# Experts' results by way of DRAM and an indirect gather, 88 slots in place of 96, and the first expert's loads moved ahead of the routing

## The chip, the cores and the metric

The kernel runs on one core of a Trainium2 chip. The metric is the device time of one execution in microseconds (us). It is hand-written engine by engine: TensorE (PE), VectorE (DVE), ScalarE (ACT), GpSimd (POOL) and the DMA queues of SP, ACT and POOL meet at semaphores only.

## The reference, cut to what matters

288 frames (256 of a prompt, 32 of running streams) of 1024 columns, all in fp32, go through two layers. Layer 0 mixes them (gated linear attention and RWKV-7) and has a dense SwiGLU. Layer 1 mixes them by retention and ends with a mixture of experts: each frame goes to two of eight.

```python
probs = softmax(h @ router);  top_p, top_i = top_k(probs, 2)
gates = sum(one_hot(top_i, 8) * (top_p / sum(top_p))[..., None], axis=-2)
for e in range(8):                     # w1, w3: 1024 x 2816, w2: 2816 x 1024
    out += gates[..., e:e+1] * ((silu(h @ w1[e]) * (h @ w3[e])) @ w2[e])
x = x + out;  y = rmsnorm(x, norm_final)
```

Run on its own inputs, the reference sends 77, 69, 77, 56, 73, 69, 70 and 85 frames to the eight experts.

## The kernel before

Activations lie transposed: `xT` (the residual) and `hT` (the normed input) hold the 1024 columns as 8 blocks `k` of 128 partitions by 288 frames. Frames on partitions come in three `GROUPS` of 128, 128 and 32. PSUM is one tile `ps` of 8 banks of 512 fp32 columns. One fp32 matmul of the program is two MATMUL instructions in the trace, each with its own LDWEIGHTS; a transpose is one. A `Tally` counts a semaphore: `made` raises it behind an instruction, `next` makes an engine wait for the next count. All engines run their own list in order.

Layer 0 and the retention stream weights through `ring`, 3 slots of 1 MB, filled by SP's queue. In the output projection of layer 0 (four units `W_OUT` of two blocks) DVE adds each block to `xT` (`abo_added`), and the dense SwiGLU follows. POOL's queue stores states, waits in order and does nothing else.

The routing follows retention: a norm (L503), the router's product (L902), transposes of `hT` to frames (L908), which ACT copies to `htok` (L1262), the softmax and top-2 on DVE, counts by products (L913 to L916). The products place each frame of an expert into one of `CAP` = 96 slots; `rounds` says how often all experts must be run so that every frame has a slot (once where no expert has more than `CAP` frames). Then PE spreads the last norm's weights over partitions by a product (L921), ACT copies them (L1265), and PE gathers the first expert's frames: `gather()` multiplies `htok` by a 0/1 matrix `take_f` (L930), 96 instructions.

The expert loop, one turn per expert, streams 33 loads of 1 MB (128 partitions x 2048 fp32) through `xring`, 11 slots. SP starts them when `slot_free` has its first 11 counts (made behind the router's product of group 0, which is the last work on memory under `xring`), the retention states are stored and `rounds_known` is there; after that a load goes out as PE gives a slot back. In a turn PE does:

- the up products `h @ w1`, `h @ w3` in six column blocks `j` (L966): the stationary operand is 64 columns of the weights, the moving one `hx`, the expert's frames (`CAP` columns), on the two halves of the array in turn; ACT takes silu, DVE multiplies into `gx_`
- between them `scatter(k)` (L937), two blocks after each of j = 1 to 4: the expert before's result `yx` times its gates (`giveT`), 288 columns, which DVE adds to `xT` (L1748)
- the next `giveT` as a product with the identity (L976), and the gather for the next expert (L930)
- the down product (L985, L987): the stationary operand is 32 slots of `gx_`, the moving one 512 columns of weights, four products side by side; ACT and DVE put it into `yx`, 96 slots by 1024 (L1291 to L1294, L1774)

After the last turn the eight scatters run alone, each followed by a DVE add and by transposes of `xT` to frames (L998); then ACT squares, DVE sums, ACT takes roots, DVE scales, and three stores end the kernel (L1297 to L1305, L1782 to L1792).

Of the kernel before, what the change touches and what calls it, by code (L numbers as in the profile page):

```python
# [14 lines left out]
ACT = mybir.ActivationFunctionType  # L15
# [4 lines left out]
P = 128  # L20
# [14 lines left out]
CAP = 96  # L35
# [68 lines left out]
class Tally:  # L104
# [50 lines left out]
    frames_tok final_dmas final_weights x_taken x_added x_out x_give x_h x_read x_y x_ready roots in_const  # L155
    eps_set lora_raw lora_shifted act_chain gate_log gate_sums gate_exps decay_sums decay_exps gla_root gla_og
    rw_kroot rw_yis rw_centred shifts_out ret_centred ret_buffer logits_centred logits_exp x_silu final_squares
    final_sums final_out dve_chain places_moved stored x_shift
# [15 lines left out]
X_PER = dict(x_give=1, x_taken=1, x_h=1, x_read=6, slot_free=33, x_y=1, x_shift=1, x_added=8, x_out=8, x_silu=6)  # L174
# [4 lines left out]
def program(nc, a, o):  # L179

    with ExitStack() as ctx:
# [137 lines left out]
        rounds = sb("rounds", [1, 1], X, I32)  # L319
# [4 lines left out]
        gx_ = sb("gx_", [P, KF, CAP], X)  # L324
        xsil = sb("xsil", [P, 2, 4 * CAP], X)
        yx = sb("yx", [CAP, D], X)
        yq = sb("yq", [CAP, 512], X)
# [4 lines left out]
        FINAL_BANKS = (0, 2, 6)  # L332
        LENT = (6, 7, 3)

# [8 lines left out]
        def count_rounds(eng):  # L343

            return eng.value_load(rounds[0:1, 0:1], min_val=1, max_val=-(-T // CAP))
# [7 lines left out]
        def _(sp):  # L353
# [87 lines left out]
            sp.wait_ge(sem["ret_stored"], 32 * 4)  # L441
            sp.wait_ge(sem["rounds_known"], 1)
            with sp.Fori(0, count_rounds(sp)) as r:
                with sp.Fori(0, NEXP) as e:
                    turn = r * NEXP + e
                    for k in range(33):
                        sp.wait_ge(sem["slot_free"], turn * 33 + (k + 1))
                        if k < 20:
                            w = X3 if k % 4 >= 2 else X1
                            kh, c0 = 4 * (k % 2), 512 * (k // 4)  # L450
                            dst = xring[:, k % RINGX, :].rearrange("p (k n) -> p k n", k=4)
                            src = w[bass.ds(e, 1), :, kh:kh + 4, c0:c0 + 512][0]
                        elif k < 22:
                            w = X3 if k % 2 else X1
                            dst = xring[:, k % RINGX, :].rearrange("p (k n) -> p k n", k=KD)
                            src = w[bass.ds(e, 1), :, :, 2560:2816][0]
                        else:
                            dst = xring[:, k % RINGX, :].rearrange("p (k n) -> p k n", k=2)
                            src = X2[bass.ds(e, 1), :, 2 * (k - 22):2 * (k - 22) + 2, :][0]
                        sp.dma_start(dst, src).then_inc(x_arrived[k % RINGX], 16)  # L460
# [5 lines left out]
        def _(pe):  # L466
# [477 lines left out]
            with pe.Fori(0, n_rounds) as r:  # L944
                with nc.Fori(0, NEXP, engines=[mybir.EngineType.PE], hint_back_edge=True) as e:
# [8 lines left out]
                    for j, (ks, width) in enumerate(X_UP):  # L954
# [898 lines left out]
```

## Time and profile before

| | |
|---|---|
| median of 3 runs (lowest to highest) | 2003.76 us (1999.17 to 2008.06) |
| the profiled execution | 2004.32 us, of which 2002.8 us are the span |
| PE, DVE, ACT, POOL busy | 92%, 19%, 12%, 1% of the span |
| DMA | 377.15 MB, mean 188 GB/s over the span |

The span runs from the first to the last instruction of the trace. A busy share says that an engine had an instruction in work, not that it ran at its best. Instructions of PE overlap, so that a duration is longer than the distance of two starts. The granted clock of PE is given as a share of 2.4 GHz.

### The profile page before, as it was taken

How to read it: one execution, taken by the hardware profiler on the slowest of the kernel's cores; microseconds unless marked ns; L12 is line 12 of the kernel's file. 1: busy time of each engine (PE TensorE's matmuls, PEld its weight loads, DVE VectorE, ACT ScalarE, POOL GpSimd, SP SyncE). 2: the span in 40 equal slices, each digit the busy share in tenths (PEclk: the TensorE clock that was granted, in tenths of full speed). 3: DMA queues.
4: the chain of work that ended last, by engine and by line, in shares of the span. 5: the costliest groups of instructions: out<-in, count | busy, mean ns of one | idle time of the engine just before them, and what ended most of it. 6: DMA issues, size and time to landing. Idle time of an engine off the chain costs nothing.

```text
span 2002.8 us, 43354 instructions
## 1 busy us (share of the span) xinstructions
PE 1836.0 (92%) x19395; PEld 1407.9 (70%) x19395; DVE 378.0 (19%) x919; ACT 243.9 (12%) x510; POOL 13.1 (1%) x22
## 2 busy tenths in 40 slices
PE   6786887878899998999998989999999999999997
PEld 3565765666677776777776678595959595959682
DVE  1324545332100001121221121010101010101002
ACT  2412120110100000111121010101010100000001
POOL 0000000000000000000000000000000000000000
PEclk9887986877999998989997979999999999999998
DMA  4131110101344343333332159999999999998990
GB/s 130 32 79 47 33 32 0 63 1 53 105 132 141 105 136 126 126 116 116 115 119 70 63 207 407 400 359 342 366 344 358 349 348 357 339 363 334 369 327 25
DMA packets 223922, 377.15 MB, mean 188 GB/s; under 512 B 9136, under 2 KB 111063, under 8 KB 223640
## 3 DMA queue, kind: packets, MB, share of 16 engines
q1 hardware_dynamic: 218086, 364.21, 51.4%
q0 software_dynamic: 1984, 6.83, 0.9%
q10 hardware_dynamic: 3698, 3.68, 0.6%
q8 instruction: 143, 2.34, 0.4%
q14 instruction: 11, 0.09, 0.0%
HBM read 368.78 MB, written 5.91 MB: 187 GB/s over the span
## 4 chain that ended last, share of the span: by engine, by line
PE 89%; DVE 6%; ACT 2%; issue 2%; DMA 0%; DVEq 0%; SPq 0%; ACTq 0%
PE ps L484 29%; PE ps L966 24%; PE ps L985 11%; PE ps L791 4%; PE ps L937 2%; PE ps L930 2%; PE ps L503 1%; PE ps L728 1%; PE ps L671 1%; PE ps L724 1%; PE ps L656 1%; PE ps L658 1%; PE ps L870 1%; PE ps L866 1%; PE ps L587 1%
## 5 line engine op out<-in xcount | busy, mean ns | idle before, releaser
L484 PE MATMUL ps<-hT,ring 128*128 128x288 f32 x1888 | 486.7, 420 | 39.2 <-ACT gx L1094 10.9
L966 PEld LDWEIGHTS ps<-hx,xring 128*64 128x64 f32 x11264 | 468.9, 137 | 35.5 <-issue 35.0
L966 PE MATMUL ps<-hx,xring 128*64 128x96 f32 x11264 | 481.2, 247 | 12.2 <-issue 10.5
L484 PEld LDWEIGHTS ps<-hT,ring 128*128 128x128 f32 x1888 | 369.8, 197 | 147.3 <-issue 37.7
L985 PE MATMUL ps<-xring,gx_ 128*32 128x512 f32 x1584 | 228.2, 592 | 0.0
L987 PE MATMUL ps<-xring,gx_ 128*32 128x512 f32 x528 | 228.1, 592 | 0.0
L985 PEld LDWEIGHTS ps<-xring,gx_ 128*32 128x32 f32 x1584 | 64.3, 110 | 154.1 <-issue 153.2
L1328 DVE TENSOR_TENSOR gx_<-xsil,ps 128x384 f32<-128x384 f32 (+1 forms) x48 | 25.0, 521 | 437.6 <-PE ps L966 437.6
L791 PE MATMUL ps<-gT,ring 128*128 (+1 forms) x352 | 85.6, 406 | 0.7 <-DVE gT L1328 0.7
L791 PEld LDWEIGHTS ps<-gT,ring 128*128 128x128 f32 x352 | 66.8, 190 | 19.5 <-DVE gT L1328 1.1
L1284 ACT ACTIVATE xsil<-ps 128x384 f32<-128x384 f32 (+1 forms) x48 | 22.3, 465 | 458.5 <-PE ps L966 458.5
L1328 DVE TENSOR_TENSOR xT<-ps,xT 128x288 f32<-128x288 f32 x96 | 43.0, 456 | 169.0 <-PE ps L791 84.2
L484 PE MATMUL ps<-yR,ring 128*128 128x288 f32 x256 | 66.4, 423 | 6.8 <-DVE yR L1328 6.8
L484 PEld LDWEIGHTS ps<-yR,ring 128*128 128x128 f32 x256 | 50.8, 200 | 21.8 <-DVE yR L1328 7.3
L1328 DVE TENSOR_TENSOR yx<-ps,yq 96x512 f32<-96x512 f32 x8 | 5.5, 687 | 285.2 <-ACT yq L1293 285.2
L987 PEld LDWEIGHTS ps<-xring,gx_ 128*32 128x32 f32 x528 | 57.4, 110 | 0.0
L937 PE MATMUL ps<-giveT,yx 96*128 96x288 f32 x144 | 46.0, 441 | 3.3 <-DVE yx L1328 3.3
L930 PE MATMUL ps<-take_f,htok 128*64 128x96 f32 x864 | 40.7, 256 | 2.5 <-issue 2.5
L930 PEld LDWEIGHTS ps<-take_f,htok 128*64 128x64 f32 x864 | 38.6, 143 | 4.7 <-issue 4.2
L1328 DVE TENSOR_TENSOR gT<-fsil,ps 128x288 f32 (+1 forms) x22 | 10.0, 454 | 158.7 <-PE ps L484 158.7
L724 PE MATMUL ps<-rst,rmt 128*128 128x128 f32 x64 | 19.7, 412 | 20.2 <-DVE rst L1331 20.2
L484 PE MATMUL ps<-yT,ring 128*128 128x288 f32 x128 | 32.9, 421 | 3.9 <-DVE epsb L1577 3.9
(352 smaller groups left out, 1378.8 us busy)
## 6 DMA issues: line engine op xcount, KB each, us to landing
xring<-in_moe_w SPq DMA_DIRECT2D x264, 1024.0 KB, 7.1
ring<-in_ret_w_in SPq DMA_DIRECT2D x24, 1024.0 KB, 5.1
ring<-in_ffn_w SPq DMA_DIRECT2D x22, 1024.0 KB, 5.3
ring<-in_ab_w_in SPq DMA_DIRECT2D x24, 512.0 KB, 3.8
ring<-in_ffn_w SPq DMA_DIRECT2D x22, 512.0 KB, 3.5
ring<-in_ret_w_out SPq DMA_DIRECT2D x8, 1024.0 KB, 5.0
ring<-in_ab_w_out SPq DMA_DIRECT2D x4, 1024.0 KB, 5.1
out<-rS POOLq DMA_DIRECT2D x8, 512.0 KB, 3.6
```

Source lines behind the costliest of these rows:

```text
L484: ins = nc.tensor.matmul(out, w[:, k, c0:c0 + m], rhs[:, k, :], start=start and k == 0, stop=stop and k == ks - 1)
L503: ins = nc.tensor.matmul(ps[:, 7, 0:T], K("ones"), yT[:, k, :], start=k == 0, stop=k == KD - 1)
L587: ins = nc.tensor.matmul(ps[:, b, cc * C:(cc + 1) * C], gst[r, slot, :], gf[r, 2, cc * C:(cc + 1) * C], start=False, stop=c == n // C - 1, ...
L724: t["rw_step"].made(nc.tensor.matmul(ps[:, 2 if c == 8 else 0, 0:P], rmt[:, c, :], rst[:, c if c < 8 else 9, :], start=True, stop=True))
L791: ins = nc.tensor.matmul(ps[:, 4 - 4 * half + n, 0:T], w[:, x, n * P:(n + 1) * P], gT[:, k + x, :], start=first and x == 0, stop=last and ...
L930: ins = nc.tensor.matmul(ps[m:m + 64, 4 + k // 4, (k % 4) * CAP:(k % 4 + 1) * CAP], htok[:, g, k * P + m:k * P + m + 64], take_f[:, g, :], ...
L937: t["x_out"].made(nc.tensor.matmul(ps[:, 4 + k % 2, 0:T], yx[:, k * P:(k + 1) * P], giveT[:, :], start=True, stop=True))
L966: ins = nc.tensor.matmul(ps[m:m + 64, 2 * (j % 2) + x, c * CAP:(c + 1) * CAP], w[:, k, c * P + m:c * P + m + 64], hx[:, kh + k, :], start= ...
L985: ins = nc.tensor.matmul(ps[m:m + 32, 6 + c, :], gx_[:, 2 * j + x, m:m + 32], w[:, x, 512 * c:512 * c + 512], start=j == 0 and x == 0, sto ...
L987: ins = nc.tensor.matmul(ps[CAP:P, LENT[g], :], gx_[:, 2 * j + 1, 32 * g:32 * g + 32], w[:, 1, 0:512], start=j == 0, stop=j == 10)
L1284: t["x_silu"].made(A(xsil[:, j % 2, 0:n], ps[:, 2 * (j % 2), 0:n], ACT.Silu))
L1328: return v.tensor_tensor(out, x, y, op)
```

## The change

`CAP` becomes 88; the down product keeps 96 rows (`TILES`), the last 8 of `gx_` zero. The scatters leave the loop. Instead ACT stores each expert's `yx` to a block of rows in DRAM (`y_rows`) in the next turn. POOL fills all 33 blocks with zeros during layer 0's output projection, and in the last turn gathers for each frame its two rows by indirect DMA into the memory of `ring`, weighs them, and adds them to `xtok`, the residual on frames, which PE and ACT make during the routing by 24 transposes and three copies. DVE works out the rows' numbers. The last expert's result is never in `y_rows` (those rows are zero); it goes by product with `giveT`, made once, after the loop, and DVE adds it to `xtok`. SP issues the first 11 loads before it waits for `rounds_known`.

```diff
-CAP = 96
+CAP = 88
+TILES = 96
+MAX_ROUNDS = -(-T // CAP)
+ZEROED = 16 * (6 + 1 + NEXP * MAX_ROUNDS)
...
-        giveT = sb("giveT", [CAP, T], X)
...
+        giveT = hT[0:CAP, KD - 1, :]
...
+        FINAL_BANKS = (4, 1, 6)
...
+        ygat = ring[:, :, :].rearrange("p g (j n) -> p g j n", j=2)
...
             sp.wait_ge(sem["slot_free"], RINGX)
             sp.wait_ge(sem["ret_stored"], 32 * 4)
+            def expert_weights(e, turn, slots):
+                for k in slots:
+                    if k != 22:
+                        sp.wait_ge(sem["slot_free"], turn * 33 + (k + (2 if k == 21 else 1)))
...
+                    sp.dma_start(dst, src).then_inc(x_arrived[k % RINGX], 16)
+            first, rest = range(RINGX), range(RINGX, 33)
+            expert_weights(0, 0, first)
             sp.wait_ge(sem["rounds_known"], 1)
...
+            last = sp.value_load(rounds[0:1, 1:2], min_val=NEXP - 1, max_val=MAX_ROUNDS * NEXP - 1)
+            with sp.Fori(0, last) as turn:
+                expert_weights(sp.snap(turn % NEXP), turn, rest)
+                expert_weights(sp.snap((turn + 1) % NEXP), turn + 1, first)
+            expert_weights(NEXP - 1, last, rest)
...
             t["frames_tok"].next(pe)
+            for g, (g0, n) in enumerate(GROUPS):
+                for k in range(KD):
+                    ins = nc.tensor.transpose(ps[0:n, 1 + 2 * g + k // 4, (k % 4) * P:(k % 4 + 1) * P], xT[:, k, g0:g0 + n], K("ident"))
+            t["x_turned"].made(ins)
             pe.wait_ge(sem["final_dmas"], 16)
+            pe.wait_ge(sem["x_copied"], KD + 1)
...
-            pe.wait_ge(sem["x_copied"], KD + 1)
+            pe.wait_ge(sem["x_copied"], KD + 2)
...
-            def scatter(k):
-                if k >= 2:
-                    t["x_added"].next(pe)
-                t["x_out"].made(nc.tensor.matmul(ps[:, 4 + k % 2, 0:T], yx[:, k * P:(k + 1) * P], giveT[:, :], start=True, stop=True))
...
-                        if 1 <= j <= 4:
-                            scatter(2 * j - 2)
-                            scatter(2 * j - 1)
-                    t["x_added"].next(pe, 2)
                     t["x_read"].next(pe)
                     t["x_give"].next(pe)
-                    for g, (g0, n) in enumerate(GROUPS):
-                        ins = nc.tensor.matmul(ps[0:CAP, 0, g0:g0 + n], give_f[:, g, :], K("ident", 0, n), start=True, stop=True)
...
+            for g, (g0, n) in enumerate(GROUPS):
+                ins = nc.tensor.matmul(ps[0:CAP, 0, g0:g0 + n], give_f[:, g, :], K("ident", 0, n), start=True, stop=True)
+            t["x_turned"].made(ins)
             t["x_y"].next(pe)
...
-            for k in range(KD):
-                scatter(k)
-                if k >= 2:
-                    turn_x(k - 2)
-            t["x_added"].next(pe, 2)
-            turn_x(KD - 2)
-            t["x_turned"].made(turn_x(KD - 1))
+            pe.wait_ge(sem["x_copied"], KD + 3)
+            for g, (g0, n) in enumerate(GROUPS):
+                for c in range(2):
+                    ins = nc.tensor.matmul(ps[0:n, FINAL_BANKS[g] + c, :], giveT[:, g0:g0 + n], yx[:, 512 * c:512 * c + 512], start=True, stop=True)
+                t["x_out"].made(ins)
...
+            t["x_turned"].next(act)
+            for g, (g0, n) in enumerate(GROUPS):
+                ins = A(xtok[0:n, g, :], ps[0:n, 1 + 2 * g:3 + 2 * g, :].rearrange("p a n -> p (a n)"), ACT.Copy)
+            t["x_copied"].made(ins)
...
+                    t["x_y"].next(act)
+                    act.dma_start(Y_ROWS[bass.ds(turn, 1)][0], yx[:, :]).then_inc(sem["y_stored"], 16)
...
-                    A(giveT[:, :], ps[0:CAP, 0, 0:T], ACT.Copy)
                     keep_frames()
+                    act.wait_ge(sem["y_stored"], turn * 16 + 16)
+                    act.wait_ge(sem["stored"], ZEROED)
...
+            t["x_copied"].made(A(giveT[:, :], ps[0:CAP, 0, 0:T], ACT.Copy))
+            for g, (g0, n) in enumerate(GROUPS):
+                t["x_ready"].next(act)
+                t["final_squares"].made(A(xtok[0:n, g, :], htok[0:n, g, :], ACT.Square, accum_out=small[0:n, g:g + 1]))
...
-            def add(k):
-                t["x_out"].next(dve)
-                t["x_added"].made(tt(xT[:, k, :], ps[:, 4 + k % 2, 0:T], xT[:, k, :], ALU.add))
...
-            t["x_y"].made(v.memset(giveT[:, :], 0.0))
+            for g, (g0, n) in enumerate(GROUPS):
+                for j in range(2):
+                    v.tensor_scalar(share[0:n, g, j:j + 1], top[0:n, g, j:j + 1], small[0:n, 12 + g:13 + g], None, ALU.mult)
+                    ins = stt(seat[0:n, g, j, :], K("cols", 0, NEXP)[0:n], topf[0:n, g, j:j + 1], place[0:n, g, 0:NEXP], ALU.is_equal, ALU.mult)
+            link(ins)
+            for g, (g0, n) in enumerate(GROUPS):
...
+            for g, (g0, n) in enumerate(GROUPS):
+                ins = v.tensor_scalar(row[0:n, g, :], line[0:n, g, 2:4], float(CAP), None, ALU.add)
+            v.memset(gx_[:, :, CAP:TILES], 0.0)
+            t["x_y"].made(v.memset(yx[:, :], 0.0))
...
-                        if 1 <= j <= 4:
-                            add(2 * j - 2)
-                            add(2 * j - 1)
                     t["slot_free"].k += 11
                     t["x_shift"].next(dve)
-                    t["x_y"].made(tt(yx[:, 0:512], ps[0:CAP, 6, :], yq[:, :], ALU.add))
+                    dve.wait_ge(sem["y_stored"], turn * 16 + 16)
+                    t["x_y"].made(tt(yx[:, 0:512], ps[0:CAP, 6, :], yq[0:CAP, :], ALU.add))
...
-            for k in range(KD):
-                add(k)
...
+            dve.wait_ge(sem["y_summed"], 14)
+            for g, (g0, n) in enumerate(GROUPS):
+                t["x_out"].next(dve)
+                t["x_ready"].made(tt(htok[0:n, g, :], ps[0:n, FINAL_BANKS[g]:FINAL_BANKS[g] + 2, :].rearrange("p a n -> p (a n)"), xtok[0:n, g, :], ALU.add))
...
-                x = ps[0:n, FINAL_BANKS[g]:FINAL_BANKS[g] + 2, :].rearrange("p a n -> p (a n)")
-                t["final_out"].made(stt(htok[0:n, g, :], x, small[0:n, 6 + g:7 + g], final_w[0:n], ALU.mult, ALU.mult))
+                t["final_out"].made(stt(htok[0:n, g, :], htok[0:n, g, :], small[0:n, 6 + g:7 + g], final_w[0:n], ALU.mult, ALU.mult))
...
+            pool.wait_ge(sem["abo_added"], 1)
+            nc.gpsimd.memset(yx[:, :], 0.0).then_inc(sem["y_summed"], 1)
+            pool.wait_ge(sem["y_summed"], 1)
+            with pool.Fori(0, 1 + NEXP * MAX_ROUNDS) as i:
+                pool.dma_start(Y_ROWS[bass.ds(i, 1)][0], yx[:, :]).then_inc(sem["stored"], 16)
+            pool.wait_ge(sem["stored"], ZEROED)
...
-            pool.wait_ge(sem["stored"], 16 * 6)
             pool.wait_ge(sem["ret_stored"], 32 * 4)
+            pool.wait_ge(sem["rounds_known"], 1)
+            pool.wait_ge(sem["x_y"], 1)
+            n_rounds = count_rounds(pool)
+            pool.wait_ge(sem["y_stored"], n_rounds * (16 * NEXP))
+            pool.sem_inc(sem["y_summed"], 1)
+            pool.wait_ge(sem["y_summed"], 2)
+            for j in range(2):
+                for g, (g0, n) in enumerate(GROUPS):
+                    pool.indirect_dma_start(ygat[0:n, g, j, :], None, y_rows[:, :], bass.IndirectOffsetOnAxis(ap=row[0:n, g, j:j + 1], axis=0)).then_inc(sem["stored"], 16)
+            pool.wait_ge(sem["stored"], ZEROED + 16 * 6)
+            for j in range(2):
+                for g, (g0, n) in enumerate(GROUPS):
+                    nc.gpsimd.tensor_scalar(ygat[0:n, g, j, :], ygat[0:n, g, j, :], share[0:n, g, j:j + 1], None, ALU.mult).then_inc(sem["y_summed"], 1)
+            pool.wait_ge(sem["y_summed"], 8)
+            for g, (g0, n) in enumerate(GROUPS):
+                nc.gpsimd.tensor_tensor(ygat[0:n, g, 0, :], ygat[0:n, g, 0, :], ygat[0:n, g, 1, :], ALU.add).then_inc(sem["y_summed"], 1)
+            pool.wait_ge(sem["y_summed"], 11)
+            for g, (g0, n) in enumerate(GROUPS):
+                nc.gpsimd.tensor_tensor(xtok[0:n, g, :], xtok[0:n, g, :], ygat[0:n, g, 0, :], ALU.add).then_inc(sem["y_summed"], 1)
```

## Rows read from the trace of the kernel before

**Rows 1.** Windows: stretch, its us, busy us of each engine, clock, DMA share, GB/s.
```profile
1183.90:1979.50 795.60, 783.11 (x14320) 596.12 (x14320) 70.29 (x164) 58.47 (x109) 0.00 (x0) 1.00 0.94 347
1979.50:2002.80 23.30, 8.66 (x40) 6.12 (x40) 12.11 (x21) 7.17 (x11) 0.00 (x0) 0.73 0.14 51
1152.00:1183.90 31.90, 26.03 (x192) 22.33 (x192) 13.50 (x79) 6.41 (x10) 0.00 (x0) 0.63 0.27 99
```

**Rows 2.** PE's groups by form: instruction, tiles, stationary, moving, count | busy, mean ns | idle.
```profile
L966 PE MATMUL ps<-hx,xring 128*64 128x96 f32 x11264 | 481.2, 247 | 12.2 <-issue 10.5 <-ACT hx L1271 1.1
L985 PE MATMUL ps<-xring,gx_ 128*32 128x512 f32 x1584 | 228.2, 592 | 0.0
```

**Rows 3.** The chain that ended last, first turn: start, us, what.
```profile
1206.19 1.17 PE ps L937 x4
...
1250.83 0.72 PE ps L976 x6
1251.55 4.34 PE ps L930 x96
```

**Rows 4.** PE's timeline in layer 0: start, us, instructions.
```profile
212.85 0.39 PE L656 MATMUL ps<-rpw 128*128 128x128 f32 x2
...
213.30 0.39 PE L656 MATMUL ps<-rpw 128*128 128x128 f32 x2
...
234.03 0.28 PE L706 MATMUL ps<-rgh,rbx 128*64 128x64 f32 x2
...
234.27 0.28 PE L706 MATMUL ps<-rgh,rbx 128*64 128x64 f32 x2
...
240.94 0.31 PE L717 MATMUL ps<-rsc,rgh 32*64 32x32 f32 x4
241.07 0.29 PE L718 MATMUL ps<-rsc,rvt 32*64 32x32 f32 x4
```

**Rows 5.** Windows early in the expert loop, and the expert loads' time to landing.
```profile
1185.00:1285.00 100.00, 97.49 (x1772) 73.73 (x1766) 6.79 (x14) 4.90 (x11) 0.00 (x0) 1.00 1.04 404
...
1265.00:1275.00 10.00, 1.00 1.03 383
...
DMA to landing us min/median/max: 4.9/7.1/16.9
```

**Rows 6.** Timeline of the routing.
```profile
1160.30 4.64 PE L908 MATMUL ps<-const,hT 128*128 128x128 f32 x24
...
1169.98 1.54 PE L916 MATMUL ps<-pick,const 128*128 128x8 f32 x6
...
1171.38 3.76 PE L921 MATMUL ps<-hT,const 1*128 1x512 f32 x4
...
1174.36 10.13 SPq L460 DMA_DIRECT2D xring<-in_moe_w  x7
...
1175.18 1.02 ACT L1265 ACTIVATE yT<-ps 128x1024 f32<-128x1024 f32 x1 [6.82 <-PE ps L921]
...
1176.30 6.49 PE L930 MATMUL ps<-take_f,htok 128*64 128x96 f32 x96 [1.16 <-issue]
```

**Rows 7.** Timeline of layer 0's output projection.
```profile
483.89 0.46 DVE L1328 TENSOR_TENSOR xT<-ps,xT 128x288 f32<-128x288 f32 x1 [5.83 <-PE ps L484]
...
487.76 0.37 SPq L365 DMA_DIRECT2D ring<-in_ab_w_out  x1
...
503.36 0.46 DVE L1328 TENSOR_TENSOR xT<-ps,xT 128x288 f32<-128x288 f32 x1 [3.49 <-PE ps L484]
```

**Rows 8.** The end: timeline, and one DVE group of it.
```profile
1980.09 1.80 ACT L1293 ACTIVATE yq<-ps 32x512 f32<-32x512 f32 x3
...
1982.75 2.76 PE L937 MATMUL ps<-giveT,yx 96*128 96x288 f32 x6 [3.33 <-DVE yx L1328]
...
1994.52 1.28 ACT L1302 ACT_TABLE_LOAD   x1
...
1999.10 1.27 DVE L1331 SCALAR_TENSOR_TENSOR htok<-ps,small,yT 32x1024 f32<-32x1024 f32 x1
```

More of the change, by code:

```diff
@@ L318, in program @@
         counts = sb("counts", [P, NEXP], X)
-        rounds = sb("rounds", [1, 1], X, I32)
+        rounds = sb("rounds", [1, 2], X, I32)
         take_f = sb("take_f", [P, 3, CAP], X)
         give_f = sb("give_f", [P, 3, CAP], X)
-        giveT = sb("giveT", [CAP, T], X)
         hx = sb("hx", [P, KD, CAP], X)
-        gx_ = sb("gx_", [P, KF, CAP], X)
+        gx_ = sb("gx_", [P, KF, TILES], X)
         xsil = sb("xsil", [P, 2, 4 * CAP], X)
         yx = sb("yx", [CAP, D], X)
-        yq = sb("yq", [CAP, 512], X)
+        xtok = sb("xtok", [P, 3, D], X)
+        seat = sb("seat", [P, 3, 2, NEXP], X)
+        line = sb("line", [P, 3, 4], X)
+        row = sb("row", [P, 3, 2], X, I32)
+        share = sb("share", [P, 3, 2], X)
         X.close()
@@ L441, in _ @@
             sp.wait_ge(sem["ret_stored"], 32 * 4)
-            sp.wait_ge(sem["rounds_known"], 1)
[L443 to L460, printed above, removed]
@@ L1277, in _ @@
                 with act.Fori(0, NEXP) as e:
-                    enter(r * NEXP + e, X_PER)
+                    turn = r * NEXP + e
+                    enter(turn, X_PER)
+                    t["x_y"].next(act)
+                    act.dma_start(Y_ROWS[bass.ds(turn, 1)][0], yx[:, :]).then_inc(sem["y_stored"], 16)
                     for j, (ks, width) in enumerate(X_UP):
@@ L1292, in _ @@
                     for g in range(3):
-                        ins = A(yq[32 * g:32 * g + 32, :], ps[CAP:P, LENT[g], :], ACT.Copy)
+                        ins = A(yq[32 * g:32 * g + 32, :], ps[TILES:P, LENT[g], :], ACT.Copy)
                     t["x_shift"].made(ins)
             t["x_turned"].next(act)
+            t["x_copied"].made(A(giveT[:, :], ps[0:CAP, 0, 0:T], ACT.Copy))
             for g, (g0, n) in enumerate(GROUPS):
-                x = ps[0:n, FINAL_BANKS[g]:FINAL_BANKS[g] + 2, :].rearrange("p a n -> p (a n)")
-                t["final_squares"].made(A(htok[0:n, g, :], x, ACT.Square))
+                t["x_ready"].next(act)
+                t["final_squares"].made(A(xtok[0:n, g, :], htok[0:n, g, :], ACT.Square, accum_out=small[0:n, g:g + 1]))
             for g, (g0, n) in enumerate(GROUPS):
-                t["final_sums"].next(act)
+                t["final_squares"].wait(act, g - 2)
                 t["roots"].made(A(small[0:n, 3 + g:4 + g], small[0:n, g:g + 1], ACT.Sqrt, bias=eps(EPS)[0:n], scale=1.0 / D))
@@ L1734, in _ @@
             link(v.tensor_scalar(small[:, 1:2], small[:, 0:1], float(CAP), 1.0, ALU.is_gt, ALU.add))
-            link(stt(small[:, 2:3], small[:, 0:1], 2.0 * CAP, small[:, 1:2], ALU.is_gt, ALU.add))
-            t["rounds_known"].made(v.tensor_copy(rounds[0:1, 0:1], small[0:1, 2:3]))
+            for x in range(2, MAX_ROUNDS):
+                link(stt(small[:, x:x + 1], small[:, 0:1], float(x * CAP), small[:, x - 1:x], ALU.is_gt, ALU.add))
+            link(v.tensor_scalar(small[:, MAX_ROUNDS:MAX_ROUNDS + 1], small[:, MAX_ROUNDS - 1:MAX_ROUNDS], float(NEXP), -1.0, ALU.mult, ALU.add))
+            t["rounds_known"].made(v.tensor_copy(rounds[0:1, 0:2], small[0:1, MAX_ROUNDS - 1:MAX_ROUNDS + 1]))
             t["rounds_known"].wait(dve)
@@ L1757, in _ @@
                 with dve.Fori(0, NEXP) as e:
-                    enter(r * NEXP + e, X_PER)
+                    turn = r * NEXP + e
+                    enter(turn, X_PER)
                     t["x_taken"].wait(dve)
@@ L1781, in _ @@
             enter(n_rounds * NEXP, X_PER)
-            for k in range(KD):
-                add(k)
+            dve.wait_ge(sem["y_summed"], 14)
             for g, (g0, n) in enumerate(GROUPS):
-                t["final_squares"].next(dve)
-                t["final_sums"].made(v.tensor_reduce(small[0:n, g:g + 1], htok[0:n, g, :], AX_X, ALU.add))
+                t["x_out"].next(dve)
+                t["x_ready"].made(tt(htok[0:n, g, :], ps[0:n, FINAL_BANKS[g]:FINAL_BANKS[g] + 2, :].rearrange("p a n -> p (a n)"), xtok[0:n, g, :], ALU.add))
             for g, (g0, n) in enumerate(GROUPS):
```

46 lines of the change are left out of this document (32 added, 14 removed).

## The prediction

> **What bounds the kernel now.** I read the page's slices first, then windows over the three stretches that the change touches. The expert loop takes 795.6 of the 2002.8 us; PE is busy in 783.1 of them at full clock [rows 1]. Eight turns make 795.6 / 8 = 99.45 us each. Ahead of it lies the routing at a clock of 0.63, behind it an end of 23.3 us at 0.73, where PE is busy a third of the time and waits for DVE and ACT in turn [rows 1].
>
> Next come PE's groups by form. The up products fill 481.2 us with 11264 instructions, 42.7 ns each, and PE sat idle only 12.2 us ahead of them; the down products fill 228.2 us [rows 2]. So PE is the bound in the loop, and work taken off PE there is time gained, unless DMA takes over. A turn streams 33 loads of 1.049 MB, 34.6 MB; at the loop's 347 GB/s that is the whole turn [rows 1]. But in the first 100 us, with SP far behind and eleven loads to catch up, the queue moved 404 GB/s [rows 5]. So 404 is what DMA can do when it is asked, and 347 is what PE asks: a turn of weights needs 34.6 / 0.404 = 85.7 us. That is the wall behind PE.
>
> **The change, part by part.**
>
> *Up products, 96 to 88 columns.* Is their time that of the moving columns or that of the weight loads? In layer 0, four instructions in a row on one half of the array take 0.24 us with 64 moving columns, and four take 0.45 us with 128 [rows 4]: 60 and 112.5 ns each, 0.82 ns per column. The line gives 86 ns at 96 columns; the loop's two halves run side by side, 2 x 42.7 = 85.4 ns each. Columns fit. Loads of 64 stationary columns on alternating halves came every 33 ns where only 32 columns moved [rows 4], less than the 39.4 ns wanted now. Eight columns less are 8 x 0.82 / 2 = 3.3 ns per instruction, 11264 x 3.3 = 37.2 us. Bounds: 0 if the loads set it, 40.1 us if the time is wholly proportional (481.2 x 8 / 96). I take 37.2.
>
> *Gathers.* The same shape, 96 instructions each: eight in the loop give 8 x 96 x 3.3 ns = 2.5 us, the one ahead of it at half clock 0.6. Sum 3.1.
>
> *Scatters out of the loop.* 1.17 us for two blocks [rows 3], four times in each of eight turns: 37.4 us. DVE's adds go too, which PE did not wait for. *The turn's `giveT` product*, 0.72 us [rows 3], is made once in place of eight times: 5.0 us.
>
> *The down products* keep 96 rows: no gain.
>
> *The new turn* is then (795.6 - 37.2 - 2.5 - 37.4 - 5.8) / 8 = 89.1 us, and DMA must bring 34.6 MB and the 0.36 MB of `yx` in it: 392 GB/s, 3% under the 404 that it showed. I cost DMA at nothing, with little cover. If it can hold only 383, the slowest of the slices in which it ran flat out [rows 5], a turn is 35.0 / 0.383 = 91.3 us and the loop 18 us longer; at its median landing of 7.1 us [rows 5] eleven slots are a long lead, so short dips are hidden.
>
> The Trainium skill speaks against this step. Its page "DMA: Bandwidth & Descriptors", section "Where 436 GB/s comes from", says that for transfers between HBM and SBUF the HBM side binds, at about 358 GB/s for one core; the 404 of [rows 5] is above that, so the trace disagrees. By that rule a turn would be 35.0 / 0.358 = 97.7 us (an estimate from the page's figure).
>
> *ACT's store of `yx`* costs an issue in a time when ACT waits for the first up products; DVE and ACT wait for its landing a turn later, 85 us against at most 16.9 for the slowest landing of a load [rows 5]. Nothing.
>
> *Routing.* Before, the gather at 1176.30 followed ACT's copy of the last norm's weights, which followed the product that ended at 1175.1 [rows 6]. That chain gets longer: behind the counts (1171.5) PE now makes 24 transposes, as many and of the same form as those of L908, 4.64 us [rows 6], and only then ACT makes three copies like that of 1.02 us, and only then PE may write the banks with the norm's product. 4.4 + 3.0 = 7.4 us on the path. Bounds: 5.1 if the transposes run at full clock (half of 4.4, and the copies), 9.7 if the contended load of the norm's row or late code adds 2. DVE's some forty new small instructions, about 7 us, lie behind `take(0)`; DVE has the 7.4 us and the gather's 6 for them, and is next needed in the first up block. Without that cover they would cost up to 7.
>
> *First loads earlier.* SP's first eleven go out when the router's first group is done, ahead of the transposes at 1160.3, in place of 1174.36 [rows 6], and nothing is queued behind them on SP. 11.5 MB at 404 GB/s are 28.6 us, so all are there by about 1189, before the up products start at about 1191. But PE hardly waited for them: the most there is to win is the 12.2 us of idle time of all eight turns [rows 2], most of it short stops that have no DMA in them. I take 1. What it does is to start the loop with a full ring, which the tighter balance needs.
>
> *Zero fill.* 33 blocks of 0.36 MB, 11.9 MB, at 404 GB/s 29 us, from the first block's add at 484 on. In that time SP's queue has the last unit of `W_OUT`, issued at 487.76 and first used when the sixth block is done, 503.3 [rows 7]: 15.5 us of cover for a load that wants 2.6 us of the engines alone, and 5.2 with half of them. If POOL's queue had them all until 514, the load would land at about 519: 16 us late. I take 1, bounds 0 and 16. POOL's own next step (the retention's first state) is hundreds of us away.
>
> *POOL's sum at the end.* It starts when the last store has landed, in the eighth turn, and DVE needs it 6.6 us after the loop: 89.1 + 6.6 = 95.7 us of cover. The trace has no POOL arithmetic and no indirect DMA. Below: 3.3 us until `yx` is there, 7.1 for the store, 2.36 MB gathered in 5.8 + 7.1 us, twelve passes over 1024 columns at DVE's 1.27 us [rows 8], 15: 38 us. Above: landings of 16.9 us and passes four times as long, 61: 104 us, 8 late. Between ends so far apart I go by the nearest row, DVE's pass, doubled: 54 us, hidden, 42 us to spare.
>
> By the Trainium skill ("GPSIMD Engine Reference", section "Engine selection") GpSimd needs about twice VectorE's time where an operation has two inputs; no run here shows it, and the sum would be hidden by it too.
>
> *The end.* Until PE's first product behind the loop nothing changes (three copies, one add, 1982.75 [rows 8]). Then twelve instructions of 512 columns: at half clock 0.82 us each, from 2.76 us for six of 288 [rows 8], at full clock 0.43 (the down products' 228.2 us [rows 2] for 2112 instructions, four side by side); group by group DVE adds (1.27), ACT squares and sums in one pass (1.02). The last square ends 12.3 to 15.5 us behind the loop; from the table load to the end it was 2002.8 - 1994.5 = 8.3 [rows 8] and stays so. 20.6 to 23.8 in place of 23.3: between 2.7 gained and 0.5 lost, I take 1.5 gained. Eight serial scatters, adds and 24 transposes go, three serial groups come.
>
> **Sum.** 37.2 + 3.1 + 37.4 + 5.0 + 1.0 + 1.5 = 85.2 gained, 7.4 + 1.0 lost: 76.8 net. The profiled execution took 2004.3 us, the median of the runs is 2003.8, so the two agree: 2004.3 - 76.8 = 1927.5 us.
>
> **Rivals.**
>
> *DMA becomes the bound.* For it: 392 of 404 GB/s, stores and gathers on the same engines, SP one slot late at the 22nd load. Against it: 404 was held for 100 us with the same mix of loads. At 383 GB/s 1945 us. 0.16.
>
> *The weight loads bound the up products*, so that fewer columns bring nothing: 1927.5 + 37.2 + 3.1 = 1968. Against it both pairs of [rows 4]. 0.05.
>
> *The zero fill starves the last unit of `W_OUT`*: 16 us, 1943. It needs POOL's queue to take nearly all. 0.07.
>
> *DMA is already at its steady pace*, and the 404 was a burst that a full queue gives for a while. Then a turn stays at 99.45 us whatever PE saves, and of the gains in the loop nothing is left: 1927.5 + 8 x (99.45 - 89.1) = 2010 us, within 0.5% of before. For it: over the whole loop the rate was 347 [rows 1]. Against it: in the stretch of 404 a full turn's mix of loads went through [rows 5], and in the rest PE, not DMA, was busy all the time [rows 1]. 0.03. The page cited above gives the half-way case: by its figure the loop would be 8 x (97.7 - 89.1) = 69 us longer, 1996 us.
>
> *POOL's sum ends last: slower.* One mechanism at one place: DVE's wait ahead of the final adds. It decides from a chain of 95.7 us on, and the kernel is slower by over 0.5% when the chain takes more than 95.7 + 86.5 = 182 us, passes of some 13 us, ten times DVE's. At 16 us each (192 + 23 = 215 us) 2047 us. Only the lack of any row speaks for it. 0.04.
>
> A second round of the experts would cost a whole loop, but the fullest expert gets 85 frames, under 88: excluded.
>
> **How the numbers follow.** The forecast holds 0.62; its own range is 1915 (all bounds on the good side: 2.9 more from the columns, 4 from the loads, 2.3 from the routing, 2.2 from end and fill) to 1938 (the columns and the routing 2.3 worse each, 6 for dips of DMA). Beyond it 0.03 for still better. The range for 8 in 10 reaches over the zero fill and the DMA bound at 383, with some more for a still lower rate: 1915 to 1958. Outside stay the load bound, DMA's steady pace and POOL, 0.12. A change of 0.5%, about what a measurement can tell from none, is 10 us. Faster: 0.62 + 0.16 + 0.05 + 0.07 + 0.03 = 0.93; same 0.03; slower 0.04.
>
> **What the profile after would show.** Up products with 128x88 at about 39.4 ns each by busy time and count (42.7 would be the load bound); no L937 in the loop; turns of 89 us at 390 GB/s or more, with idle time ahead of L966 if DMA binds; the first gather some 7 us later, behind ACT's copies; a wait of PE for `ring` near 503 if the fill starves it; DVE's last adds released by PE and not by POOL. Wrong it would be by a turn over 91 us or by a POOL chain that outlasts its cover.

## The result and the profile after

The changed kernel takes 1994.58 us (median of 18 runs, 1986.07 to 2001.84); the kernel before took 2004.22 us (median of 18). The ratio is 0.995, 95% interval 0.9932 to 0.9967: some 10 us faster, a small difference, but clear of none, where 76.8 us had been forecast. The profiled execution has a span of 1984.5 us, 18.3 less than before's; it was the shortest of the 18, where before's lay in the middle, so its traces show more gain than the medians. First its windows, which answer to [rows 1]: window, its length, then each engine's busy us and instructions (PE, PEld, DVE, ACT, POOL), granted clock, DMA share, GB/s.

```profile
1152.00:1183.65 31.65, 23.82 (x182) 19.63 (x180) 14.29 (x112) 9.18 (x13) 0.00 (x0) 0.64 0.89 344
1183.65:1961.00 777.35, 704.61 (x14144) 532.26 (x14144) 38.88 (x100) 54.44 (x100) 36.56 (x18) 1.00 0.94 351
1961.00:1984.50 23.50, 10.18 (x22) 3.07 (x18) 8.70 (x13) 8.17 (x15) 0.00 (x0) 0.62 0.14 51
```

The loop takes 777.4 us, 97.2 a turn, not 89.1. PE is busy for 704.6 of them (before 783.1), so its work fell by 78.5 us, but it now sits idle for 72.7 where it was idle for 12.5. Where the idle time lies is told by PE's groups by form, beside [rows 2] (instruction, tiles, stationary, moving, count | busy, mean ns | idle us ahead of them and what ended it):

```profile
L984 PE MATMUL ps<-hx,xring 128*64 128x88 f32 x11264 | 446.3, 240 | 66.6 <-issue 65.4 <-ACT hx L1281 1.1
L997 PE MATMUL ps<-xring,gx_ 128*32 128x512 f32 x1584 | 228.2, 593 | 0.0
...
L956 PE MATMUL ps<-take_f,htok 128*64 128x88 f32 x864 | 39.2, 249 | 8.4 <-issue 8.4
```

The up products come at 446.3 / 11264 = 39.6 ns, as forecast, but 66.6 us of idle time stand ahead of them and 8.4 ahead of the gathers. None of it is a wait for `xring`: it ended by "issue", which means that PE waited for no semaphore that the trace shows. SP, which sends the loads, waited for PE instead to give slots back, for 604 us of the loop (waits of SP: us in total, times, the longest):

```profile
SPq L472 <- PE ps L984: 415.8, 167, 16.1
SPq L472 <- PE ps L999: 188.2, 77, 7.9
```

PE's timeline of the second turn (start, us, instruction, count, idle time ahead):

```profile
1276.88 3.86 PE L984 MATMUL ps<-hx,xring 128*64 128x88 f32 x96
1281.43 5.08 PE L984 MATMUL ps<-hx,xring 128*64 128x88 f32 x128 [0.70 <-issue]
1288.49 5.07 PE L984 MATMUL ps<-hx,xring 128*64 128x88 f32 x128 [1.98 <-issue]
1294.16 5.08 PE L984 MATMUL ps<-hx,xring 128*64 128x88 f32 x128 [0.59 <-issue]
```

The stops have a period: 127 or 128 matmuls, which with their weight loads are 256 instructions. A slot of the ring is only 64 matmuls, and the stops don't care for slots. What comes in such portions stands in the queues of the loop (packets, MB, share of the engines; q1 brings the weights, q10 takes ACT's stores):

```profile
q1 hardware_dynamic: 119248, 265.31, 91.0%
q10 hardware_dynamic: 792, 2.88, 1.0%
q8 instruction: 119, 1.95, 0.9%
```

The queue named "instruction" moved 119 packets of 16.4 KB in eight turns, 14.9 a turn. A turn has 1768 matmuls and as many weight loads, 3536 instructions, 13.8 times 256 (waits and loop control are not in that count). So PE's code is fetched anew in every turn, in blocks of about 256 instructions, over the DMA engines that also bring the weights. Before, the same queue moved 120 packets in the loop.

The trace has the time of every packet, and it settles what the stops are. Three packets of that queue ended at 1279.98, 1287.04 and 1292.84 us; PE started again at 1281.43, 1288.49 and 1294.16, the three stops of the timeline above. In the whole loop PE stopped 75 times for over 0.2 us ahead of the up products and gathers, 72.5 us in all, and every one of these stops ended 1.2 to 1.6 us behind the end of such a packet.

From this came the **code theory**: with weights filling DMA, a block of code comes later than PE has worked off 256 short instructions, so PE stops at the ends of blocks. Its rivals: **weights** (the loads themselves come too late, or DMA can't bring more than 361 to 366 GB/s), and **PE's sequencer** (stops of its own that have nothing to do with DMA).

### The profile page after: what moved, and what is told of

Read it like the earlier page. It is cut to its first block, busy times and chain, and to the rows that moved or that the text cites. A ratio compares the mean times of both kernels' runs of the same rounds, so it can differ in the third digit from the quotient of the medians.

```text
span 1984.5 us, 43026 instructions
## 1 busy us (share of the span) xinstructions
PE 1752.5 (88%) x19221; PEld 1338.0 (67%) x19221; DVE 346.9 (17%) x888; ACT 243.4 (12%) x509; POOL 67.8 (3%) x74
## 4 chain that ended last, share of the span: by engine, by line
PE 85%; DVE 5%; issue 5%; ACT 2%; DMA 2%; DVEq 0%; SPq 0%; ACTq 0%
PE ps L505 28%; PE ps L984 22%; PE ps L997 11%; PE ps L812 4%; PE ps L956 2%; DMA ring<-in_ffn_w 1%; PE ps L524 1%; PE ps L692 1%; PE ps L749 1%; PE ps L745 1%; PE ps L677 1%; PE ps L679 1%; PE ps L608 1%; PE ps L891 1%; PE ps L642 1%
## 5 line engine op out<-in xcount | busy, mean ns | idle before, releaser
L984 PE MATMUL ps<-hx,xring 128*64 128x88 f32 x11264 | 446.3, 240 | 66.6 <-issue 65.4
L984 PEld LDWEIGHTS ps<-hx,xring 128*64 128x64 f32 x11264 | 434.2, 137 | 83.3 <-issue 83.3
L1344 DVE TENSOR_TENSOR gx_<-xsil,ps 128x352 f32<-128x352 f32 (+1 forms) x48 | 23.6, 491 | 457.3 <-PE ps L984 457.3
L1297 ACT ACTIVATE xsil<-ps 128x352 f32<-128x352 f32 (+1 forms) x48 | 21.1, 439 | 427.4 <-PE ps L984 427.4
L1344 DVE TENSOR_TENSOR yx<-ps,yT 88x512 f32<-88x512 f32 x8 | 5.5, 686 | 284.2 <-ACT yT L1307 284.2
L956 PE MATMUL ps<-take_f,htok 128*64 128x88 f32 x864 | 39.2, 249 | 8.4 <-issue 8.4
L956 PEld LDWEIGHTS ps<-take_f,htok 128*64 128x64 f32 x864 | 36.8, 144 | 11.4 <-issue 11.4
L1344 DVE TENSOR_TENSOR xT<-ps,xT 128x288 f32<-128x288 f32 x24 | 10.1, 454 | 161.2 <-PE ps L812 84.2
L1872 POOL DMA_INDIRECT ring<-y_rows,row x6 | 5.7, 942 | 821.0 <-POOLq L1868 819.5
```

The costliest lines, as they stand in the source:

```text
L956: ins = nc.tensor.matmul(ps[m:m + 64, 4 + k // 4, (k % 4) * CAP:(k % 4 + 1) * CAP], htok[:, g, k * P + m:k * P + m + 64], take_f[:, g, :], ...
L984: ins = nc.tensor.matmul(ps[m:m + 64, 2 * (j % 2) + x, c * CAP:(c + 1) * CAP], w[:, k, c * P + m:c * P + m + 64], hx[:, kh + k, :], start= ...
L1297: t["x_silu"].made(A(xsil[:, j % 2, 0:n], ps[:, 2 * (j % 2), 0:n], ACT.Silu))
L1344: return v.tensor_tensor(out, x, y, op)
```

## The experiments

Where an edit is to loads, `sp.dma_start(dst, src)` in `expert_weights` is the line. Group lines, timelines and loop lengths are of one execution each; the same loop differed by 5.5 us between two of them (777.8 us here, 783.3 in the run of the early transposes).

**Small loads.** `if not isinstance(turn, int): dst, src = dst[0:16], src[0:16]` (only the first eleven loads come with a plain number as `turn`)

> Every load after the first eleven brings only 16 of the 128 partitions, so the other partitions of the experts' weights are left out (the products run on old weights); semaphores, waits and PE's instructions are those of the changed kernel. In the changed kernel a turn takes 97.2 us with 8.2 us of PE idle in the up products and 1 in the gather, at stops every 128 matmuls. Code theory (PE's instructions are fetched in blocks of 16 KB through the same DMA engines, and a block arrives late when these are full of weights): idle time of L984 from 65.4 us to under 10, a turn near 89.1 us, 1925 to 1932 us. Weights theory (PE waits for the weights): the same. Third theory (the stops belong to PE's sequencer and have nothing to do with DMA): no change, 1985 to 2000 us.

1905.69 us, ratio 0.9507 (0.947 to 0.9544), some 20 us under what was expected. All 1408 up products of a turn run in one piece, and the idle time is gone (timeline of the second turn, then the group):

```profile
1273.31 53.61 PE L986 MATMUL ps<-hx,xring 128*64 128x88 f32 x1408
```
```profile
L986 PE MATMUL ps<-hx,xring 128*64 128x88 f32 x11264 | 429.4, 239 | 2.8 <-issue 1.8 <-ACT hx L1283 1.1
```

The theory of a sequencer that stops by itself falls: PE's instructions are the same here. From the second turn on, the last packet of code had ended a median 3.7 us before PE went from one block to the next; with full loads it was 1.5 us, with the stop in it. The packets themselves were no slower with full loads (0.94 us at the median, 1.09 with small ones), but they began late: a median 3.5 us after PE had entered the block before, in place of 0.0.

The loop is 687.4 us: DMA traffic costs the changed kernel 90.4 us, 71 of them idle time and 19 busy time (705.0 against 685.6). Most of the 19 are the ends of stretches: products start 38.1 ns apart in both runs, but the last one ahead of a stop is counted with its full 240 ns, 0.2 us more for each stop.

**The same in the kernel before.** `if k >= 11: dst, src = dst[0:16], src[0:16]`

> The kernel before, but the loads from the twelfth on in every turn bring only 16 of 128 partitions (the rest of a slot keeps older numbers), so that DMA has little to do while PE's work stays. PE bound before, as the prediction had it: only the 12.2 us of idle time ahead of the up products go, 1990 to 1997 us, and the difference to the changed kernel with small loads (1905.7) is the sum over PE's work, 84 to 91 us. If DMA already set the pace of the kernel before: 1905 to 1960 us.

1992.03 us, ratio 0.9951 (0.9929 to 0.9974), as expected if PE was the bound; the loop took 782.8 us in place of 795.5. PE did bound the kernel before: DMA traffic cost it 12.7 us, or somewhat more, since a third of the loads are whole here. And without the traffic PE's work is worth about what the sum said: at most 782.8 - 687.4 = 95.4 us in the loop, against 82.9 in the prediction.

**Two loads in flight.** In `expert_weights`, for `k >= 2` (and likewise across turns), with turns written out: `sp.wait_ge(x_arrived[(k - 2) % RINGX], turn * 48 + 16 * ((k - 2) // RINGX + 1))`

> SP sends a load only when the one two before it has landed, so that at most two are in flight (the turns are written out on SP, for one round of the experts). Code theory: a block of instructions finds shorter queues in front of it, the stops get shorter: idle of L984 30 to 55 us instead of 65, 1960 to 1985 us, as long as two in flight still bring 35 MB a turn. Weights theory: what PE waits for comes later still, idle above 65 us, 2000 us or more.

2000.24 us, ratio 1.0001 (0.9974 to 1.0029). The group by form:

```profile
L987 PE MATMUL ps<-hx,xring 128*64 128x88 f32 x11264 | 453.3, 241 | 58.8 <-issue 35.9 <-DMA xring<-in_moe_w 19.2 <-DVE gx_ L1347 1.9
```

With less queued ahead of the code its stops fell from 65.4 to 35.9 us, but waits for weights took the place of most of the difference, at 352 GB/s and a DMA share of 0.98. The stops fell as the code theory had it, the total came where the weights theory had put it. Both are real: here the weights became late too. (The trace is of an execution of 1983.49 us, the shortest of ten.)

**More code.** Behind every second up product of the program (every fourth MATMUL of the trace) `pe.sem_inc(sem["in_rows"], 1)`, once with full loads and once with the small ones.

> A semaphore increment that nobody waits for behind every second up product: 352 more PE instructions in a turn, 12.5% more code in the up part, the same matmuls, loads and waits. Code theory: 128 matmuls need 1.125 blocks, a block takes about 5.9 us under load whatever is in it, so the up part grows by about 8 us a turn: 2040 to 2070 us, stops every 114 matmuls. Weights theory: the increments go by in the shadow of the matmuls or cost little: 1985 to 2005 us, stops where they were.

> The increments of the run with more code together with the small loads of the first run (again 7 of 8 parts of the weights are left out). It tells what the increments cost by themselves. Code theory: with the DMA queues nearly empty the code comes in time, so the time is that of the run with small loads, within 10 us. If the increments themselves hold PE up, it is longer by what the run with more code is longer than the changed kernel.

2172.88 us (ratio 1.084) and 2039.65 us (1.0175): both miss what was expected, the first by over 100 us, the second by 134 (2039.65 - 1905.69). The place of the stops came as the code theory had it: a stretch now holds 113 or 114 products, which with their weight loads and increments are again 256 instructions. This is the timeline with small loads:

```profile
1301.20 4.86 PE L986 MATMUL ps<-hx,xring 128*64 128x88 f32 x114 [0.48 <-issue]
1307.26 5.02 PE L986 MATMUL ps<-hx,xring 128*64 128x88 f32 x113 [1.19 <-issue]
1313.52 4.66 PE L986 MATMUL ps<-hx,xring 128*64 128x88 f32 x113 [1.25 <-issue]
```

So the period follows the count of instructions, not that of products or slots. But it also shows stops with DMA at a share of 0.18: 84.9 us of "issue" ahead of the up products. All 94 stops of over 0.2 us in this loop ended 1.2 to 2.1 us behind a packet of code, so here code came late with little traffic, which the code theory had excluded. Full loads add to it: per block of 256 instructions (88 and 11 more for 2816 increments; busy and idle time of the up products) 6.80 us in place of 5.68, against 5.83 and 4.91 without the increments. Part of the 1.1 us is the granted clock, 0.94 in the loop with full loads and 1.00 with small ones.

**Half as much code.** The loop over `m` goes from the up products and gathers; one instruction has 128 stationary columns:

```diff
-for m in (0, 64):
-    ins = nc.tensor.matmul(ps[m:m + 64, 2 * (j % 2) + x, c * CAP:(c + 1) * CAP], w[:, k, c * P + m:c * P + m + 64], hx[:, kh + k, :],
+ins = nc.tensor.matmul(ps[:, 2 * (j % 2) + x, c * CAP:(c + 1) * CAP], w[:, k, c * P:c * P + P], hx[:, kh + k, :],
...
```

> The changed kernel, but the up products and gathers take 128 stationary columns in one instruction, where two instructions took 64 each: the same sums with half as many instructions there. Code theory: PE's code of a turn falls from 227 to about 131 KB; 256 instructions of it last 128 x 79 to 84 ns = 10.1 to 10.8 us, far longer than the 5.5 to 7 us that a block of code seemed to take under full weight traffic, so the idle time ahead of the up products falls from 66.6 us to under 12 and ahead of the gathers from 8.4 to under 2. Busy time of the up products stays at 446 us if columns set it, and is 473 us if the weight loads do (the router's products on whole tiles came every 167 ns at half clock, 84 at full). 1932 to 1961 us. Weights theory (DMA brings no more than the 361 to 366 GB/s seen): the stops turn into waits for xring and the time stays at 1985 to 2000. If whole weight loads are not hidden behind the products at all, an instruction takes 79 + 84 ns and the kernel about 2450 us.

2203.34 us, ratio 1.0993 (1.094 to 1.1046), far from the 1932 to 1961 expected: as a version it fails, as an experiment on the stops it speaks. Its group, and the code queue in its loop (the trace is of an execution of 2282.01 us):

```profile
L982 PE MATMUL ps<-hx,xring 128*128 128x88 f32 x5632 | 772.0, 311 | 4.9 <-issue 3.8 <-ACT hx L1279 1.1
```
```profile
q8 instruction: 71, 1.16, 0.4%
```

71 blocks in place of 119, and with all the weights moved the stops are gone: 66.6 us became 4.9, the gathers' 8.4 became 1.2. The next kernel with whole tiles shows the same in an execution of 2196.91 us: 3.9 and 1.2. The time was lost in PE: at full clock an instruction comes every 112 ns (361 in a stretch of 40.5 us), where two halves take 79, which makes some 186 us for 5632 of them. And the granted clock, 1.00 in the loop of the changed kernel, stayed at half (0.50) from the loop's start at 1197 to 1342, with PE busy all the time, and was 0.85 on the mean of the loop. Whole weight loads are covered by the products less well than had been read from the router's. Since this PE asks for only 257 GB/s on the mean (290 in that window), the run alone doesn't part few blocks from little traffic.

**Seven eighths of the bytes.** `n = dst.shape[2] // 8 * 7; dst, src = dst[:, :, 0:n], src[:, :, 0:n]`

> The changed kernel, but behind turn 0's first eleven every load brings only seven eighths of its columns (the rest of a slot keeps older numbers): 30.3 MB a turn in place of 34.6, with as many loads and instructions. It asks how near to its limit DMA has to be for the stops. Code theory, with the wait of a block of code growing with what is queued ahead of it: the idle time ahead of the up products falls from 66.6 us to 10 to 35, 1920 to 1962 us. If it is the share of DMA that matters and not the margin (small loads: 54 GB/s and 2.8 us), it falls by an eighth, 58 us, 1985. If weights were what PE waited for at 361 GB/s: a turn is then 85 to 87 us and PE the bound, 1905 to 1915 us.

1957.92 us (two runs), ratio 0.9779 (0.9726 to 0.9832), idle time 35.4 us ahead of the up products (33.9 "issue"), no wait for `xring`, turns of 92.5 us. With an eighth less traffic nearly half of the idle time goes, far more than an eighth: it is the margin of DMA that counts. The weights theory's 85 to 87 us a turn falls. The 53 stops of over 0.2 us that are left all ended 1.3 to 1.6 us behind a packet of code.

**96 slots.** `CAP = 96`

> The changed kernel with 96 slots per expert in place of 88, all else as it is. Sum over PE's work, as in the prediction: 37 + 3 us slower than the changed kernel, 2035 us. Code theory and weights theory alike: the eight columns come out of the stops, so that busy time of the up products rises to 481 us and idle time ahead of them falls from 66.6 to 25 to 40 us: 1988 to 2003 us.

1992.1 us, ratio 0.994 (0.9912 to 0.9968), as expected and the same as with 88:

```profile
L984 PE MATMUL ps<-hx,xring 128*64 128x96 f32 x11264 | 483.1, 247 | 34.3 <-issue 32.7 <-ACT hx L1281 1.1
```

Eight columns cost 36.8 us of busy time (37.2 forecast) and take 32.3 us off the stops. So the columns of the change bring nothing at full traffic. Divide the up products' busy and idle time by their 8 x 11 blocks of 256 instructions: 513 / 88 = 5.83 us with 88 columns, 517 / 88 = 5.88 with 96, and before, with the scatters between them (37.4 us and one more block in all [rows 2, 3]), 531 / 89 = 5.96. With seven eighths of the bytes it is 5.46, with small loads 4.91, which is PE's own time.

**The routing.** PE's 24 transposes of `x` and ACT's copies move from behind the placing to behind `norm()`, ahead of the router, first on top of the whole tiles, then alone; then with three loads in flight.

> The first kernel of this set (whole stationary tiles), and the transposes of x made while DVE takes the last norm's root, ahead of the router, in place of behind the placing: PE sits idle there for 3.2 us and ACT for longer. The 7.4 us that the routing lost should come back but for some 2 us that the router waits longer: 4 to 7 us under that kernel, 1926 to 1956 us by the code theory; 1979 to 1996 by the weights theory.

> The changed kernel with the transposes of x, and ACT's copies of them, moved from behind the placing to ahead of the router, where PE waits for DVE's last norm. If the routing's 7.4 us of loss is these 24 transposes and three copies on the path, and nothing else, they come back whole: in the kernel with whole tiles this move took the stretch from the router's products to the first gather from 31.5 to 20.9 us. So 10 to 11 us under the changed kernel, 1984 us; the loop, 97 us a turn, stays. If the early transposes hold up the router or the norm by as much: 1994 us.

> The kernel of the early transposes, with loads of at most three slots in flight (SP waits for the load three back; two were in flight in the run before, which cut the stops to 36 us and gave 19 us of waits for xring). If the code waits behind the queued loads and three in flight are enough to keep DMA full: stops 45 to 55, waits for xring under 8, 5 to 15 us under that kernel, 1970 to 1980 us. If what DMA can bring in all is the limit, the stops turn into waits one for one: the same as that kernel, 1984 us.

With whole tiles the stretch from the router's products to the gather fell from 31.5 to 20.9 us, while the granted clock in the loop (0.92 in this execution, 0.85 in that of the whole tiles alone) made the total useless for a comparison (2196.9 us its lowest). Alone the move gives 1984.32 us, ratio 0.9897 (0.9859 to 0.9935): the 10 us that were expected under the changed kernel by the medians, though the intervals of the two ratios touch. Its timeline:

```profile
1165.27 8.03 PE L927 MATMUL ps<-w_router,hT 128*128 128x8 f32 x48 [0.58 <-DVE hT L1347]
...
1187.26 5.48 PE L956 MATMUL ps<-take_f,htok 128*64 128x88 f32 x96 [1.16 <-ACT yT L1275]
```

22.0 us from the router to the gather, against 31.5 in the changed kernel and 24.0 before. With three loads in flight: 1981.22 us, ratio 0.9906 (0.9877 to 0.9936), idle 58.6 us ahead of the up products and no wait for `xring`, loop 769.6 us. The stops fell less than the 45 to 55 us expected, and the total can't be told from the run without the limit. These two have the lowest times of all versions with right results: 1% under the kernel before, some 0.5% under the changed kernel, with intervals that touch.

## Why the prediction was wrong

**The step that failed** is in the sum of the new turn: "I cost DMA at nothing, with little cover". DMA's cost was 90.4 us in the changed kernel's loop, not as a wait for weights but as PE's stops for its own code. The prediction weighed DMA as a wall for weights alone, 392 against 404 GB/s; the loop then ran at 351, and PE waited for no weight. The prediction's own sign of being wrong, a turn over 91 us, came: 97.2. The sign of what would be hit lay in the rows: the idle time of [rows 2], 10.5 of 12.2 us by "issue", was written off as "short stops that have no DMA in them". Those stops are PE waiting for code, and code comes over DMA: in the kernel before, too, 18 of the 20 stops of over 0.2 us ended 1.2 to 1.75 us behind a packet of code, the other two within 2.0. The work taken off PE was the time in which the next block arrived. Of the 82.9 us that the sum took off the loop, 18 came out. The loop's account, from four runs:

| | full loads | small loads | DMA traffic costs |
|---|---|---|---|
| before | 795.5 us | 782.8 | 12.7 |
| after | 777.8 | 687.4 | 90.4 |
| gained | 17.7 | 95.4 | -77.7 |

In the kernel before two thirds of the loads were made small, in the changed one nearly all. So 12.7 is a lower bound, and 95.4 an upper one.

**Right** was PE's work: the columns (36.8 us of busy time where 37.2 had been forecast), the scatters and `giveT`, in all 78.5 us less busy time in the loop of 82.9. The weight loads of 64 columns bound nothing.

**Routing** lost 7.3 us up to the loop's start, where 7.4 had been forecast: 31.5 in place of 24.0 us from router to gather, by the steps named, and a gather 0.2 us shorter. Timeline of the changed kernel, beside [rows 6]:

```profile
1163.49 4.89 PE L942 MATMUL ps<-const,xT 128*128 128x128 f32 x24
...
1168.42 2.82 ACT L1272 ACTIVATE xtok<-ps 128x1024 f32<-128x1024 f32 x3 [7.14 <-PE ps L942]
...
1171.39 3.75 PE L947 MATMUL ps<-hT,const 1*128 1x512 f32 x4 [3.00 <-ACT xtok L1272]
...
1176.29 6.30 PE L956 MATMUL ps<-take_f,htok 128*64 128x88 f32 x96 [1.16 <-issue]
```

**The zero fill** cost some 3.4 us where 1 had been taken, not at `W_OUT`, whose blocks kept their pace, but one step later: PE waited for FFN weights, which before it didn't, and the FFN took 3.9 us longer. PE's waits: us in total, times, the longest.

```profile
PE ps L505 <- DMA ring<-in_ffn_w: 3.4, 2, 1.8
```

**POOL's sum** was hidden, as forecast by the middle estimate: it ended at 1921.5, 45 us before DVE's add at 1966.9, where 42 to spare had been forecast (timeline from the first indirect DMA; the loop ends at 1961):

```profile
1874.33 1.04 POOL L1872 DMA_INDIRECT ring<-y_rows,row x1 [819.46 <-POOLq L1868]
...
1890.40 16.96 POOL L1876 TENSOR_SCALAR ring<-ring,share 128x1024 f32<-128x1024 f32 x6 [8.90 <-DMA ring<-y_rows,row]
1907.44 6.98 POOL L1879 TENSOR_TENSOR ring<-ring 128x1024 f32<-128x1024 f32 x3
1914.50 6.97 POOL L1882 TENSOR_TENSOR xtok<-xtok,ring 128x1024 f32<-128x1024 f32 x3
```

**The end** takes 23.5 us, 23.3 before, not 1.5 less: of PE's twelve products the first four starts came 0.43 to 0.53 us apart and the rest 0.85 to 0.99, most of them at half clock (0.62 on the mean of the stretch), near the upper end of that term.

**The first loads** did come earlier (344 GB/s in the stretch of the routing, 99 before), but what that is worth can't be read from the idle time, which is that of the code.

**The sum in the profile:** 18.2 gained in the loop, 7.3 lost in the routing, 0.2 at the end; the router began 7.6 us earlier in this execution, with nothing of the change ahead of it but the fill, which costs. Without these 7.6 and with the fill's 3.4 it is 18.2 - 7.3 - 0.2 - 3.4 = 7.3 us; the medians show 9.6.

**The rivals.** The one that came nearest in time, "DMA is already at its steady pace" (2010 us, 0.03), had the right symptom, a turn that stays near 99 us whatever PE saves, by another mechanism: the loads were not late, landing in 7.3 us at the median, and SP waited for slots of the ring, not PE for loads. The rule of the Trainium skill's "DMA: Bandwidth & Descriptors", section "Where 436 GB/s comes from", about 358 GB/s between HBM and SBUF, gave an estimate of 97.7 us a turn, and 97.2 came out. By the runs the agreement is one of numbers only: in the changed kernel no load was waited for, and with seven eighths of the bytes a turn took 92.5 us, not the 85.9 of PE's own pace. Where two loads were in flight the rate did stop at 352 with DMA busy all the time.

**What stays open:** that PE waits for blocks of code is shown by the packets' times, and that full loads make the blocks late by the runs with fewer bytes. Why a packet of code begins late isn't shown: it can have waited behind weight packets, or PE's sequencer can have asked for it late. The run with more code and small loads, where blocks were late with little traffic, says that traffic isn't the only reason. And what of the 90.4 us a better order of loads could win back isn't known: with three loads in flight the loop took 769.6 us, 8 to 14 less than in the two traces without the limit, and the total showed no gain.

## What to carry to other kernels

Count PE's instructions in a loop beside its bytes: where the body is far longer than one block of code and DMA is full, a stretch of short instructions has a floor (here 5.8 to 6.0 us for 256 instructions at some 350 GB/s), and work taken off PE above that floor buys idle time. With semaphore increments between the products it was 5.7 us even with little traffic. Short idle times that end by "issue" at a fixed count of instructions are the sign of it, a packet of the instruction queue that ends just before each restart is the proof, and a run with the loads cut to an eighth tells in one go what a loop would take if DMA were free; run it before believing that PE is the bound. Transposes and copies that are needed only at the end are best put into an earlier wait, not behind the last dependency.

## What was not expected of the hardware

- Code of a loop is fetched again in each turn: 119 packets of 16.4 KB on the instruction queue in eight turns, 71 when 6.0 blocks a turn were taken out (752 matmuls and their loads are 5.9 blocks).
- Weight loads of 128 columns with 88 moving ones: 112 ns an instruction at full clock, against 79 for two of 64 columns on the halves of the array.
- PE started again 1.2 to 1.6 us after the end of the packet of code that it had waited for, at all 75 stops of the changed kernel's loop.
- A semaphore increment behind every fourth MATMUL cost 48 ns each with small loads (134 us for 2816), but 83 of the 134 us are stops at the ends of code blocks.
- GpSimd takes longer for one input and a scalar (2.83 us for a pass, 16.96 / 6) than for two inputs (2.33, 6.98 / 3). "GPSIMD Engine Reference" in the Trainium skill, section "Engine selection", says that two inputs take about twice VectorE's time; VectorE's pass of two inputs, one of them in PSUM, took 1.22 us here, so for two inputs the trace agrees. The section also has one-input operations at about line rate; here the pass with one input took longer than the one with two, so there the trace differs, and the measurement decides.
